# Attention in whole tiles with one modulation chunk a step, earlier output projections and an earlier wide ring

## The chip, the cores and the metric

The kernel runs on one NeuronCore of one Trainium2 chip. TensorE (PE) multiplies matrices into PSUM, VectorE (DVE) and ScalarE (ACT) work elementwise, GpSimd (POOL) and SyncE (SP) mostly issue DMA transfers. Each engine takes its own instructions in program order and waits on semaphores for the others. The metric is the device time of one execution in microseconds (us); lower is better. TensorE's clock is granted at one of two levels, 1.2 or 2.4 GHz; the profile gives the mean granted share of 2.4 GHz for a stretch.

## The reference, cut to what matters

Two layers over 640 tokens in five tiles of 128: four tiles of latent ("sample") tokens and one of context ("prompt") tokens. Every layer has a mixer, gated and added to the residual, and then a PEER mixer that picks 16 experts per head and token.

```python
# layer 0, second part of the mixer: windowed attention, one softmax over
# 128 cached keys, a band of +-128 latent keys and a learned sink
probs = jax.nn.softmax(jnp.concatenate(logits + [sink_logit], axis=-1), axis=-1)
# every layer: modulation rows from the condition, and PEER
mod = (jax.nn.silu(cond) @ p['w_mod'][l] + p['b_mod'][l])
sh1, sc1, g1, sh2, sc2, g2 = jnp.split(mod, 6, axis=-1)
x = x + g1 * y
h = rmsnorm(x, norm2_g) * (1 + sc2) + sh2
act = jax.nn.gelu(jnp.einsum('thkd,td->thk', u[eidx], xb))   # 16 rows u, v of 16384
out = jnp.einsum('thk,thkd->td', g * act, v[eidx])           # per token and head
```

There are 8 query heads in two key groups of four, 8 PEER heads, and 16 experts for each head and token. Layer 1's mixer is a bidirectional gated recurrence (RG-LRU) in place of the attention.

## The kernel before

The program runs in phases with a barrier between them: the first modulation chunks, the HGRN2 heads, the attention, and then one long phase, `trunk`, which holds everything from the output projection of layer 0 to the end.

**Attention.** The function `attention` loops over four query groups `g` and, inside each, over ten steps `s`, a step being one tile `b` and one key group `kv`. A step has a chain over four engines: TensorE's `logits` into PSUM (`L[kv]`); VectorE's masked maximum (line 934, `tensor_tensor_reduce`) and its negative (938, which counts `nm_done`); ScalarE's exponential and that of the sink (856, 858); VectorE's sum, reciprocal and scaling (945 to 949, `pn_done`); TensorE's transposes (1029); ScalarE's copy of them (864); TensorE's product with the values (1040). A step's stages are staggered over neighbouring steps. Tiles differ in width: the two middle sample tiles see 4 blocks of 128 keys, the first and last sample tile 3, the prompt tile 1. At the start of each `g` ScalarE copies the queries to `QG` (846), and at its end it copies the output of all five tiles (868).

**Modulation chunks in the same loop.** The remaining 20 chunks (`LATER`) of `w_mod`, 2 MB each, are multiplied in two parts for accuracy. Of each half of a chunk ScalarE makes the upper part `whi` (`high_half`, line 828), VectorE the rest `wlo` (`low_half`, 877), and TensorE multiplies both (`products`, 991: four matmuls for a half and a part). `finish` (885 to 894) adds the bias, and for a scale row the gain, and GpSimd stores the row to memory (813). `whi` and `wlo` have one buffer each, in two halves, so `low_half` of a chunk waits for `mlo_used`, TensorE's products with the same half of the chunk before. A half goes with each step, so that a tile has one chunk.

**The trunk.** PEER's work is a list of 1280 slots: 160 units (layer, head, tile) of 16 slots, one slot being one expert row of 8 KB for each of 128 tokens. GpSimd gathers a slot by an indirect DMA into a ring (1351), VectorE forms the dot product (`dot`, 1859), ScalarE its gelu (1440), a diagonal matrix of the weights is made (VectorE's `weight`, 1868), and TensorE accumulates (`accumulate`, 2190), which frees the ring's place. Each engine runs over the slots and, between them, takes other work from a generator `background()` whose `yield n` says "after slot n". That work is the output projection of each tile (`project`, 2103, eight steps of `k`), `residual` and `norm` on VectorE, `root_mean_square` and copies on ScalarE, transposes (`turn`), queries (`tile_query`, `query_step`) and `scores`, and in slots 512 to 640 the recurrence of layer 1. The routing of a unit (`route_a` to `route_d`) gives the indices for its gathers.

**The ring.** It has ten places (`RING`), of which six (`SMALL`) may be used while the other four hold the output weights `w_out`: in slots 0 to 63, and from slot 512 (`SAMPLE`) to 655. GpSimd waits at slot 64 (`INTERVAL`) for the fifth projection. In slots 512 to 639 (`made_by_act`) ScalarE makes the diagonals too, and takes the gelu of two slots in one instruction.

## Time and profile before

| | |
|---|---|
| median of 3 executions | 4273.33 us (4269.6 to 4282.84) |
| the profiled execution | 4282.77 us, span 4281.1 us, mean granted clock 0.834 |
| PE busy | 3030.0 us (71%) |
| DVE busy | 3128.3 us (73%) |
| ACT busy | 1290.1 us (30%) |
| POOL busy | 1533.1 us (36%) |
| DMA | 1494.40 MB, mean 349 GB/s |

The span is the time from the first to the last instruction of the profiled execution; its own device time is a little longer. Busy shares are means over stages with different limits, so they don't say by themselves what bounds a stage. In a timeline row the numbers are the start and the length in us, then the engine, the line of the kernel, the operation, what it writes and reads with shapes, and the count of merged instructions; a bracket tells the idle time before it and what ended it.

### The profile page before, as it was taken

To read this page: it belongs to the slowest core of one execution; us is meant where nothing else is said; L and a number is where in the kernel's file an instruction comes from. 1 tells how busy PE (TensorE), PEld (TensorE's weight loads), DVE (VectorE), ACT (ScalarE), POOL (GpSimd) and SP (SyncE) were. 2 spreads that over 40 slices of the span, in tenths; PEclk is the share of its full clock that TensorE was granted. 3 is DMA by queue.
4 is the path that set the end of the run, shared out by engine and by line. 5 is a ranking of instruction groups with operands and counts; after the bars stand their busy time and mean duration, and the time that the engine had idled before them with its cause. 6 is when DMAs were issued, how large, how long until landed. Compare 5 with 4: busy or idle time off the path is not lost.

```text
span 4281.1 us, 46950 instructions
## 1 busy us (share of the span) xinstructions
PE 3030.0 (71%) x15312; PEld 1099.2 (26%) x15312; DVE 3128.3 (73%) x7614; ACT 1290.1 (30%) x2949; POOL 1533.1 (36%) x1356
## 2 busy tenths in 40 slices
PE   5898877776766766766799777666666576666665
PEld 3665443221111211111233232121221212221110
DVE  3433874778888888888666667878769787778786
ACT  3332651222212222123476332232323322222111
POOL 0000101344444544444323334434344344434442
PEclk8999998987977878867899888789788898877777
DMA  4102536999999999999889889999999999999997
GB/s 159 43 28 95 197 139 231 344 377 426 426 426 427 422 416 425 410 419 416 322 313 334 327 312 406 426 398 422 384 406 411 390 424 426 427 419 422 426 421 320
DMA packets 229274, 1494.40 MB, mean 349 GB/s; under 512 B 26394, under 2 KB 49738, under 8 KB 56872
## 3 DMA queue, kind: packets, MB, share of 16 engines
q0 software_dynamic: 185792, 1342.45, 76.5%
q1 hardware_dynamic: 35364, 133.29, 8.3%
q10 hardware_dynamic: 7880, 15.76, 1.0%
q8 instruction: 116, 1.90, 0.2%
q14 instruction: 122, 1.00, 0.1%
HBM read 1488.02 MB, written 3.38 MB: 348 GB/s over the span
## 4 chain that ended last, share of the span: by engine, by line
DMA 27%; DVE 23%; PE 19%; issue 11%; ACT 4%; POOL 1%; DVEq 1%; ACTq 0%; POOLq 0%; SPq 0%
DMA trunk_ring<-in_uv,trunk_index 24%; PE trunk_acc L2190 10%; DVE trunk_ring L1859 5%; DVE trunk_diag L1868 3%; DMA trunk_wbuf<-in_w_lru 2%; POOL trunk_ring L1351 1%; PE trunk_qp L2103 1%; DVE trunk_onehot L1834 1%; DVE trunk_onehot L1830 1%; PE trunk_qp L2227 1%; DVE trunk_pick L1837 1%; DVE trunk_work L1795 1%; PE trunk_q L2227 1%; PE trunk_qp L2149 1%; DVE trunk_besti L1800 1%
## 5 line engine op out<-in xcount | busy, mean ns | idle before, releaser
L2190 PE MATMUL trunk_acc<-trunk_ring,trunk_diag 64*64 64x512 f32 x10240 | 1710.2, 768 | 1029.9 <-DVE trunk_diag L1868 946.8
L1351 POOL DMA_INDIRECT trunk_ring<-in_uv,trunk_index x1280 | 1497.0, 1170 | 2111.9 <-PE trunk_acc L2190 1940.4
L1859 DVE CUSTOM_DVE_ANT_0 trunk_ring<-trunk_ring,HY 128x1024 f32<-128x1024 f32 x1280 | 1561.4, 1222 | 511.8 <-DMA trunk_ring<-in_uv,trunk_index 489.3
L1440 ACT ACTIVATE trunk_acts<-trunk_dots 128x1 f32<-128x1 f32 (+1 forms) x1216 | 244.1, 203 | 2243.3 <-DVE trunk_dots L1859 2242.0
L2190 PEld LDWEIGHTS trunk_acc<-trunk_ring,trunk_diag 64*64 64x64 f32 x10240 | 342.6, 155 | 2217.2 <-DVE trunk_diag L1868 1891.8
L1868 DVE TENSOR_SCALAR trunk_diag<-ident,trunk_acts,trunk_gate 128x128 f32<-128x128 f32 x1152 | 395.1, 343 | 106.2 <-ACT trunk_acts L1440 106.2
L2149 PE MATMUL trunk_qp<-HT,trunk_wbuf 128*128 128x512 f32 x448 | 272.5, 692 | 0.0
L1440 ACT ACT_TABLE_LOAD x129 | 165.5, 1283 | 35.9 <-DVE trunk_dots L1859 33.7
L1432 ACT ACTIVATE trunk_tmp<-trunk_acc 64x512 f32<-64x512 f32 x264 | 155.3, 588 | 5.0 <-PE trunk_acc L2190 2.1
L2149 PEld LDWEIGHTS trunk_qp<-HT,trunk_wbuf 128*128 128x128 f32 x448 | 71.7, 201 | 211.4 <-issue 211.4
L2103 PE MATMUL trunk_qp<-trunk_ring,HY 128*128 128x512 f32 x224 | 109.3, 620 | 5.1 <-DMA trunk_ring<-in_w_out 3.0
L2142 PEld LDWEIGHTS trunk_q<-HT,trunk_wbuf 128*128 128x128 f32 x768 | 99.4, 209 | 32.3 <-issue 30.8
L426 POOL COPY hgrn_Vm<-hgrn_V 64x640 f32<-64x640 f32 x8 | 5.7, 715 | 278.2 <-ACT hgrn_V L456 278.0
L2227 PE MATMUL trunk_q<-HT,trunk_wbuf 128*128 128x128 f32 (+1 forms) x304 | 65.0, 376 | 56.4 <-DMA trunk_wbuf<-in_w_lru 56.4
L1859 DVE DVE_READ_ACCUMULATOR2_ANT trunk_dots<- 128x1 f32 x1280 | 104.4, 82 | 0.0
L2142 PE MATMUL trunk_q<-HT,trunk_wbuf 128*128 128x128 f32 x768 | 103.5, 295 | 1.1 <-ACT HT L1392 1.1
L1421 ACT ACT_TABLE_LOAD x80 | 102.6, 1283 | 1.4
L1876 DVE TENSOR_TENSOR trunk_tmp<-trunk_tmp,trunk_G 128x1024 f32<-128x1024 f32 x66 | 80.5, 1219 | 4.2 <-ACT trunk_tmp L1432 4.1
L1878 DVE TENSOR_TENSOR X<-X,trunk_tmp 128x1024 f32<-128x1024 f32 x66 | 80.8, 1225 | 2.3
L1792 DVE MAX8 trunk_best<-trunk_sc 128x8 f32<-128x128 f32 x160 | 39.4, 288 | 54.9 <-PE trunk_sc L2166 54.8
L580 PE MATMUL hgrn_D<-HT,hgrn_wfb 128*128 128x512 f32 (+1 forms) x256 | 72.5, 443 | 1.1 <-ACT HT L137 1.1
L877 DVE TENSOR_TENSOR att_wlo<-att_wm,att_whi 128x2048 fp32r<-128x2048 f32 x22 | 50.3, 2288 | 29.3 <-ACT att_whi L828 16.1
(334 smaller groups left out, 3295.2 us busy)
## 6 DMA issues: line engine op xcount, KB each, us to landing
trunk_wbuf<-in_w_q SPq DMA_DIRECT2D x24, 1024.0 KB, 8.9
att_wm<-in_w_mod SPq DMA_DIRECT2D x11, 2048.0 KB, 8.2
trunk_ring<-in_uv,trunk_index POOLq DMA_INDIRECT x1280, 16.5
watt<-in_w_mod SPq DMA_DIRECT2D x9, 2048.0 KB, 8.0
trunk_wbuf<-in_w_lru SPq DMA_DIRECT2D x16, 1024.0 KB, 14.8
trunk_wbuf<-in_w_rg SPq DMA_DIRECT2D x8, 1024.0 KB, 13.2
mod_wmod<-in_w_mod SPq DMA_DIRECT2D x3, 2048.0 KB, 13.9
hgrn_wqvg<-in_w_hgrn_qvg SPq DMA_DIRECT2D x4, 1536.0 KB, 6.5
```

The costliest lines, as they stand in the source:

```text
L1351: pool.indirect_dma_start(ring[:, slot, :], None, uv[:, :], bass.IndirectOffsetOnAxis(ap=index[:, u % 2, s:s + 1], axis=0), element_offset ...
L1421: act.activation(expo[:, :], top[:, :], ACT.Exp, bias=negtop[:, 0:1], accum_out=total[:, 0:1]).then_inc(exp_done, 1)
L1432: last = act.activation(tmp[r * HALF:(r + 1) * HALF, c * 512:(c + 1) * 512], acc[acc_of(u)][c * HALF:(c + 1) * HALF, r * 512:(r + 1) * 512 ...
L1440: act.activation(acts[:, j:j + n], dots[:, j:j + n], ACT.Gelu_apprx_tanh).then_inc(act_done, n)
L1859: dve.tensor_tensor_reduce(u_rows, u_rows, HY[:, b, :], 1.0, 0.0, ALU.mult, ALU.add, dots[:, j:j + 1]).then_inc(dot_done, 1)
L1868: dve.tensor_scalar(diag[:, g % NDIAG, :], ident[:, :], acts[:, j:j + 1], gate[:, u % 2, g % TOPK:g % TOPK + 1], ALU.mult, ALU.mult).then_ ...
L1878: dve.tensor_tensor(X[:, b, :], X[:, b, :], tmp[:, :], ALU.add).then_inc(added, 1)
L2103: last = pe.matmul(dst[:, lo:lo + 512], HY[:, b, k * P:(k + 1) * P], weights_of(k)[:, lo:lo + 512], start=(k == 0), stop=(k == KD - 1), sk ...
L2142: last = pe.matmul(q0[:, half * P:(half + 1) * P], wq[:, k * 2 * P + half * P:k * 2 * P + (half + 1) * P], HT[:, k, b * P:(b + 1) * P], st ...
L2149: return pe.matmul(qp[:, half * LS:(half + 1) * LS], wq[:, k * 2 * P + half * P:k * 2 * P + (half + 1) * P], HT[:, k, 0:LS], start=(k == 0 ...
L2190: last = pe.matmul(acc[acc_of(u)][c * HALF:(c + 1) * HALF, r * 512:(r + 1) * 512], diag[rows, g % NDIAG, rows], ring[rows, slot, D + c * 5 ...
L2227: last = pe.matmul(psum(i), w[:, k * 2 * P + c * P:k * 2 * P + (c + 1) * P], HT[:, k, tokens], start=(k == 0), stop=(k == KD - 1), skip_gr ...
```

## The change

**Attention** now runs over 20 steps `q`, a step being one tile with both key groups. VectorE does the two maxima, then both negatives together in a `scalar_tensor_tensor` and a `tensor_tensor`; ScalarE does two exponentials, one for both sinks, and copies both transposed tiles at once. `QG` is gone; the output is copied for each tile. A whole modulation chunk goes with each step: `high_half(q + 2)`, `low_half(q + 1)` and `finish(q)`, and TensorE's order in a step is the next tile's logits, the upper products of chunk q + 1, the lower products of chunk q, the values of tile q - 2, the transposes of tile q - 1. `L` and `LG` have one buffer a key group, so the next logits wait for `nm_done` of this tile. **Trunk:** the projections of tiles 2 to 4 move to earlier slots (the whole of tile 2 before the first slot), tile 0 is routed before tile 1's norm, the ring's four other places are open from slot 32 (`GROWS`), and each slot has a gelu of its own.

```diff
+                for q in range(STEPS + 3):
+                    if q < STEPS:
+                        g, b = divmod(q, NB)
+                        lo, hi = columns(b)
+                        c = slice(lo * P, hi * P)
+                        act.wait_ge(nm_done, q + 1)
+                        for kv in range(2):
+                            act.activation(PR[:, q % 2, kv, c], LG[:, kv, c], ACT.Exp, bias=nm[:, q % 2, kv:kv + 1],
+                                           accum_out=den[:, q % 2, kv:kv + 1])
+                        act.activation(es[:, q % 2, :], ns[:, q % 2, :], ACT.Exp).then_inc(exp_done, 1)
...
+                    if q + 2 < LATER:
+                        for p in range(2):
+                            high_half(q + 2, p)
...
+                for q in range(STEPS + 1):
+                    if q < STEPS:
+                        g, b = divmod(q, NB)
+                        lo, hi = columns(b)
+                        c = slice(lo * P, hi * P)
+                        wait_apart(dve, lg_done, q + 1)
+                        if q:
+                            dve.wait_ge(exp_done, q)
+                        for kv in range(2):
+                            r.add(dve.tensor_tensor_reduce(LG[:, kv, c], L[kv][:, c],
                                                            band[:, :, :].rearrange("p a k -> p (a k)")[:, c],
...
+                                                           SCALE, -3e38, ALU.add, ALU.max, mx[:, q % 2, kv:kv + 1]))
+                        r.wait()
+                        r.add(dve.scalar_tensor_tensor(out=nm[:, q % 2, :], in0=mx[:, q % 2, :], scalar=-1.0, in1=nsink[:, :, g],
+                                                       op0=ALU.mult, op1=ALU.min))
+                        r.wait()
+                        dve.tensor_tensor(ns[:, q % 2, :], nm[:, q % 2, :], sink[:, :, g], ALU.add).then_inc(nm_done, 1)
+                    if q >= 1:
+                        v = (q - 1) % 2
+                        lo, hi = columns((q - 1) % NB)
+                        c = slice(lo * P, hi * P)
+                        dve.wait_ge(exp_done, q)
+                        r.add(dve.tensor_tensor(rd[:, v, :], den[:, v, :], es[:, v, :], ALU.add))
+                        r.wait()
+                        r.add(dve.reciprocal(rd[:, v, :], rd[:, v, :]))
+                        r.wait()
+                        for kv in range(2):
+                            dve.tensor_scalar(PR[:, v, kv, c], PR[:, v, kv, c], rd[:, v, kv:kv + 1], None, ALU.mult).then_inc(pn_done, 1)
+                    if q + 1 < LATER:
+                        for p in range(2):
+                            low_half(q + 1, p)
+                    if q < LATER:
+                        finish(q)
...
+                def logits(q):
+                    g, b = divmod(q, NB)
+                    if q:
+                        pe.wait_ge(nm_done, q)
+                    for n, keys in spans(b):
+                        cols = keys.shape[1]
+                        for kv in range(2):
+                            rows = slice(kv * HD, (kv + 1) * HD)
+                            last = pe.matmul(L[kv][:, n * P:n * P + cols], QT[rows, g, b * P:(b + 1) * P], keys[rows, :],
                                              start=True, stop=True)
...
+                for q in range(STEPS + 2):
+                    if q + 1 < STEPS:
+                        logits(q + 1)
+                    if q + 1 < LATER:
+                        for p in range(2):
+                            products(q + 1, p, False)
+                    if q < LATER:
+                        for p in range(2):
+                            products(q, p, True)
+                    if q >= 2:
...
+                        for n in range(lo, hi):
+                            for kv in range(2):
+                                last = pe.matmul(O[q % 2][kv * HD:(kv + 1) * HD, :], values(b, n)[:, kv * HD:(kv + 1) * HD],
+                                                 PT[:, kv, n * P:(n + 1) * P], start=(n == lo), stop=(n == hi - 1),
+                                                 skip_group_check=True)
+                        last.then_inc(pv_done, 1)
...
     for g in range(SLOTS_IN_ALL):
-        if g < SB * TOPK or SAMPLE <= g < SPAN + TOPK:
+        if g < GROWS or SAMPLE <= g < SPAN + TOPK:
             allowed = range(SMALL)
...
-                    if g == INTERVAL:
+                    if g == GROWS:
                         pool.wait_ge(projected, NB)
...
-                def gelu(g, n=1):
-
-                    act.wait_ge(dot_done, g + n)
+                def gelu(g):
+                    act.wait_ge(dot_done, g + 1)
                     j = g % (2 * TOPK)
-                    act.activation(acts[:, j:j + n], dots[:, j:j + n], ACT.Gelu_apprx_tanh).then_inc(act_done, n)
+                    act.activation(acts[:, j:j + 1], dots[:, j:j + 1], ACT.Gelu_apprx_tanh).then_inc(act_done, 1)
...
-                    if not made_by_act(g):
-                        gelu(g)
-                    elif g % 2:
-                        gelu(g - 1, 2)
-                        weight(g - 1)
+                    gelu(g)
+                    if made_by_act(g):
                         weight(g)
```

```diff
                     load_row(G2, 0, 5, 0, g2_in)
                     root_mean_square(0)
                     store_turned(0, qp)
+                    store_first(0, 0)
+                    exponent(0)
                     root_mean_square(1)
-                    store_first(0, 0)
-                    store_turned(1, qp)
-                    exponent(0)
+                    store_turned(1, acc[1])
                     store_first(1, 1)
+                    yield 3
+                    root_mean_square(2)
                     yield 7
-                    root_mean_square(2)
+                    store_turned(2, acc[1])
                     yield 10
-                    store_turned(2, qp)
+                    store_first(2, 2)
                     yield 13
-                    store_first(2, 2)
-                    yield 23
                     root_mean_square(3)
-                    yield 26
+                    yield 16
                     store_turned(3, qp)
                     act.wait_ge(h_ready, SB)
                     rows_for(0, 1)
-                    yield 29
+                    yield 19
                     store_first(3, 3)
-                    yield 39
+                    yield 27
+                    root_mean_square(4)
+                    yield 31
+                    store_turned(4, qp)
+                    yield 41
                     store_query(0, 1, 0)
-                    yield 47
+                    yield 49
                     store_query(0, 1, 1)
-                    yield 56
-                    root_mean_square(4)
-                    yield 59
-                    store_turned(4, qp)
-                    yield 62
+                    yield 51
                     store_prompt(4, 0)
-                    yield 67
+                    yield 54
                     store_prompt(5, 1)
...
                     yield -1
                     residual(0, acc[0])
                     norm(0)
-                    residual(1, acc[1])
-                    norm(1)
                     r = route_a(0)
                     route_b(r)
                     route_c(r, 0)
                     route_d(r, 0)
-                    yield 6
+                    residual(1, acc[1])
+                    norm(1)
+                    yield 2
                     residual(2, qp)
-                    yield 8
+                    yield 4
                     norm(2)
-                    yield 22
+                    yield 12
                     residual(3, qp)
-                    yield 24
+                    yield 14
                     norm(3)
-                    yield 55
+                    yield 26
                     residual(4, qp)
-                    yield 57
+                    yield 28
                     norm(4)
...
                     if first:
-                        if u < 2:
-                            pe.wait_ge(gated, u + 1)
+                        if u == 0:
+                            pe.wait_ge(gated, 1)
+                        elif u == 1:
+                            pe.wait_ge(h_stored, 3)
...
                         project(0, acc[0], [2 * i, 2 * i + 1], resident)
                     project(1, acc[1], range(0, KD // 2), resident)
                     turn(0, qp)
-                    project(1, acc[1], range(KD // 2, KD), resident)
                     wq = piece(("q", 0, 0))
                     pe.wait_ge(h_stored, 1)
                     for half in range(2):
                         tile_query(0, wq, 0, half)
                     scores(0)
-                    turn(1, qp)
+                    project(1, acc[1], range(KD // 2, KD), resident)
+                    project(2, qp, range(0, KD), resident)
+                    pe.wait_ge(gated, 2)
+                    turn(1, acc[1])
                     pe.wait_ge(h_stored, 2)
                     for half in range(2):
                         tile_query(1, wq, 1, half)
-                    project(2, qp, range(0, KD // 2), resident)
-                    for k in range(KD // 2, KD):
-                        yield k - KD // 2
-                        project(2, qp, [k], resident)
-                    yield 9
-                    pe.wait_ge(gated, 3)
-                    turn(2, qp)
-                    for half in range(2):
-                        yield 11 + half
-                        pe.wait_ge(h_stored, 3)
-                        tile_query(2, wq, 2, half)
-                    yield from projections(3, 12)
-                    yield 25
+                    for k in range(KD):
+                        yield 3 + k
+                        if k == 0:
+                            pe.wait_ge(gated, 3)
+                        if k == 4:
+                            turn(2, acc[1])
+                        if k >= 6:
+                            pe.wait_ge(h_stored, 3)
+                            tile_query(2, wq, 2, k - 6)
+                        project(3, qp, [k], resident)
+                    yield 15
                     pe.wait_ge(gated, 4)
                     turn(3, qp)
-                    for half in range(2):
-                        yield 27 + half
-                        pe.wait_ge(h_stored, 4)
-                        tile_query(3, wq, 3, half)
+                    for k in range(KD):
+                        yield 17 + k
+                        if k < 2:
+                            pe.wait_ge(h_stored, 4)
+                            tile_query(3, wq, 3, k)
+                        project(4, qp, [k], resident)
+                    yield 30
+                    pe.wait_ge(gated, 5)
+                    turn(4, qp)
                     w1 = piece(("q", 0, 1))
                     for half in range(2):
                         for k in range(KD):
-                            yield 30 + half * KD + k
+                            yield 32 + half * KD + k
+                            if k == 0 and half == 0:
+                                pe.wait_ge(h_stored, 5)
                             last = query_step(w1, half, k)
                         last.then_inc(q_done, 1)
-                    for k in range(KD):
-                        yield 47 + k
-                        if k == 0:
-                            pe.wait_ge(q_stored, 2)
-                        project(4, qp, [k], resident)
-                    yield 58
-                    pe.wait_ge(gated, 5)
-                    turn(4, qp)
                     for half in range(2):
-                        yield 60 + half
-                        pe.wait_ge(h_stored, 5)
-                        last = tile_query(4, wq, 4, half)
+                        yield 48 + half
+                        tile_query(4, wq, 4, half)
                     for half in range(2):
-                        yield 63 + half
+                        yield 51 + half
                         last = tile_query(5, w1, 4, half)
```

## Rows read from the trace of the kernel before

**Rows 1.** Busy time by stage: stretch, its length, PE, PEld, DVE, ACT, POOL, clock, DMA.

```profile
422.00:640.00 218.00, 176.63 (x872) 100.98 (x872) 170.42 (x324) 129.37 (x209) 21.23 (x41) 0.91 0.48 170
700.00:803.00 103.00, 74.16 (x342) 26.16 (x344) 71.23 (x174) 25.64 (x58) 37.20 (x33) 0.83 0.86 317
...
1161.00:1244.00 83.00, 51.52 (x292) 12.52 (x284) 67.55 (x173) 17.81 (x50) 39.31 (x33) 0.77 1.01 427
2165.00:2230.00 65.00, 61.56 (x236) 23.14 (x240) 46.77 (x95) 43.54 (x87) 18.48 (x16) 0.95 0.86 314
2436.00:2492.00 56.00, 41.92 (x214) 16.84 (x216) 33.35 (x81) 19.95 (x52) 17.43 (x16) 0.85 0.83 310
```

**Rows 2.** Timeline of VectorE in the attention loop: start, length, operation.

```profile
604.50 0.67 DVE L885 TENSOR_TENSOR att_mrow<-att_A,att_mrow 2x512 f32<-2x512 f32 x1
...
606.63 0.69 DVE L934 CUSTOM_DVE_ANT_0 att_LG<-att_A,att_band 128x512 f32<-128x512 f32 x1
...
607.37 0.21 DVE L938 TENSOR_SCALAR att_nm<-att_mx,att_sink 128x1 f32<-128x1 f32 x1
...
608.28 2.28 DVE L877 TENSOR_TENSOR att_wlo<-watt,att_whi 128x2048 fp32r<-128x2048 f32 x1
610.49 0.68 DVE L934 CUSTOM_DVE_ANT_0 att_LG<-att_A,att_band 128x512 f32<-128x512 f32 x1
```

**Rows 3.** Timeline of TensorE in the same stretch of the attention loop.

```profile
603.70 0.48 PE L1013 MATMUL att_A<-att_QT,att_QG 64*128 64x128 f32 x2
...
604.77 1.10 PE L991 MATMUL att_A<-att_whi,cond 128*34 128x512 f32 x4
605.71 1.09 PE L991 MATMUL att_A<-att_wlo,cond 128*34 128x512 f32 x4
608.42 0.66 PE L1029 MATMUL att_A<-ident,att_PR 128*128 128x128 f32 x4 [1.62 <-DVE att_PR L949]
```

**Rows 4.** Timeline of TensorE where both key groups' logits follow each other.

```profile
482.40 0.50 PE L1013 MATMUL att_A<-att_CKT,att_QG 64*128 64x128 f32 x4 [1.42 <-ACT att_QG L846]
```

**Rows 5.** VectorE groups by shape from 422 to 640: busy, mean ns.

```profile
L934 DVE CUSTOM_DVE_ANT_0 att_LG<-att_A,att_band 128x384 f32<-128x384 f32 x16 | 8.9, 555 | 15.9 <-PE att_A L1013 15.7
...
L934 DVE CUSTOM_DVE_ANT_0 att_LG<-att_A,att_band 128x128 f32<-128x128 f32 x8 | 2.3, 287 | 0.1
```

**Rows 6.** Timeline of TensorE in a stretch at the lower clock.

```profile
623.22 1.92 PE L991 MATMUL att_A<-att_whi,cond 128*34 128x512 f32 x4
```

**Rows 7.** Timeline of TensorE at the trunk's start.

```profile
676.55 1.09 PE L2116 MATMUL trunk_qp<-ident,HY 128*128 128x128 f32 x8 [1.42 <-DVE HY L1773]
...
684.35 3.73 PE L2142 MATMUL trunk_q<-HT,trunk_wbuf 128*128 128x128 f32 x32
689.10 0.68 PE L2166 MATMUL trunk_sc<-trunk_keys,trunk_qS 128*128 128x128 f32 x4 [1.02 <-ACT trunk_qS L1406]
```

**Rows 8.** Timeline of ScalarE there.

```profile
677.68 1.02 ACT L1392 ACTIVATE HT<-trunk_qp 128x1024 f32<-128x1024 f32 x1 [3.96 <-PE trunk_qp L2116]
```

**Rows 9.** Timeline of VectorE there.

```profile
691.38 0.49 DVE L1792 MAX8 trunk_best<-trunk_sc 128x8 f32<-128x128 f32 x2
```

**Rows 10.** Timeline of GpSimd there: the first gather.

```profile
700.32 1.01 POOL L1351 DMA_INDIRECT trunk_ring<-in_uv,trunk_index  x1 [62.73 <-DVE trunk_index L1840]
```

**Rows 11.** Stretches of L1859 alone (two instructions a slot): VectorE, clock, DMA.

```profile
813.00:909.40 96.40, 39.34 (x64) 0.91 0.90 353
909.40:1080.50 171.10, 78.72 (x128) 0.81 1.01 426
```

**Rows 12.** ScalarE groups from 2044 to 2545: busy, mean ns.

```profile
L1440 ACT ACT_TABLE_LOAD x21 | 26.9, 1283 | 33.9 <-DVE trunk_dots L1859 33.7
```

**Rows 13.** Timeline of ScalarE inside the recurrence stretch.

```profile
2226.10 1.28 ACT L1440 ACT_TABLE_LOAD   x1
2227.40 0.20 ACT L1440 ACTIVATE trunk_acts<-trunk_dots 128x2 f32<-128x2 f32 x1
```

**Rows 14.** Timeline of TensorE there.

```profile
2228.48 3.69 PE L2190 MATMUL trunk_acc<-trunk_ring,trunk_diag 64*64 64x512 f32 x16 [3.25 <-ACT trunk_diag L1450]
```

More of the change, by code:

```diff
@@ L723, in half_of @@
             return slice(p * HALVES, (p + 1) * HALVES)
-        def chunk_at(eng, t):
-            lead = {"act": 4, "dve": 3}[eng]
-            j, p = divmod(t + lead, 2)
-            return (j, p) if 0 <= j < LATER else None
         def spans(b):
@@ L828, in high_half @@
                     act.activation(whi[:, half_of(p)], wm[i][:, half_of(p)], ACT.Copy).then_inc(mhi_done, 1)
-                for t in (-4, -3):
-                    high_half(*chunk_at("act", t))
+                for p in range(2):
+                    high_half(0, p)
                 act.wait_ge(projected, NB)
@@ L895, in finish @@
                                              op0=ALU.add, op1=ALU.mult).then_inc(mrow_done, 1)
-                def chunk_piece(t):
-                    if chunk_at("dve", t):
-                        low_half(*chunk_at("dve", t))
-                    if t >= 0 and t % 2 == 0:
-                        finish(t // 2)
                 dve.wait_ge(tables_in, 32)
@@ L921, in _ @@
                     if b < 2:
[L922 removed]
+                        low_half(0, b)
                 dve.wait_ge(mask_step, 3)
                 dve.wait_ge(sink_in, 16)
[L925 to L953 removed]
@@ new lines, in logits @@
+                def logits(q):
[7 more added lines that the diff above has]
+                            last = pe.matmul(L[kv][:, n * P:n * P + cols], QT[rows, g, b * P:(b + 1) * P], keys[rows, :],
+                                             start=True, stop=True)
+                    last.then_inc(lg_done, 1)
```

157 lines of the change are left out of this document (46 added, 111 removed).

## The prediction

> **What bounds the kernel now.** I read the page first, for the order of the stages, and then the busy time by stage [rows 1]. The reader is to see three kinds of stage. From 422 to 640 us, the attention with the modulation chunks, DMA moves only 170 GB/s and no engine is full: DVE works 170 of 218 us, PE 177. It is bound by a chain over several engines. In the steady trunk (the row 1161:1244) the DMA share is 1.01 at 427 GB/s: the gathers set the pace, and time saved on an engine there is worth nothing. Between these, at the start of the trunk (700:803) and in the slots where ScalarE makes the diagonals (2165:2230, 2436:2492), DMA stands at 310 to 317 GB/s, so that something else decides. The change touches just these three stages, and what it moves in them is passed on to the end, because the DMA-bound stretches behind only shift. I price each stage by itself.
>
> **Attention: the work per tile.** Now a tile and its chunk take two steps, and 20 tiles take 218 us, 10.9 us each [rows 1]. VectorE's own work for one half of a chunk and one key group can be read from start to start [rows 2]: 3.86 us from one maximum (606.63) to the next (610.49), of which `low_half` is 2.21; `finish` adds 2.13 once a chunk where there is a gain and, being three like operations, about 1.42 where there is none. So VectorE's floor is near 9.2 us a tile, and the change hardly lowers it: one of two negatives, sums and reciprocals goes (0.2 us or less each), the two maxima, scalings and `low_half`s stay. Staging of `QG` and the group ends go, an estimate of a few us in all.
>
> **Attention: the new wait.** What counts is the order. In the new program the next tile's logits wait for `nm_done` of this tile, and on TensorE's queue behind these logits stand the upper products of chunk q + 1 (8 matmuls), and only then the lower products of chunk q. `low_half(q + 1)` on VectorE overwrites `wlo`, so it waits for those lower products; behind it on VectorE are its second half, `finish(q)` and the next maxima, which give the next `nm_done`. That is a closed ring of waits which nothing in the program breaks, once per tile. Before, the logits of the next step wait for `nm_done` of the step before this one, so the products could run beside VectorE's work; 1.62 us of PE idle in a step is the trace of that slack [rows 3]. The ring, at full clock, for a tile with four key blocks:
> - logits of both key groups: 1.07, from 603.70 to 604.77, is one group [rows 3]. Two groups side by side cost no more: four matmul records of two groups take 0.50, two records of one group 0.48 [rows 3, 4].
> - 12 products, the upper eight and four lower: groups of four start 0.94 apart and the last takes 1.09, so 2.97 [rows 3].
> - two handovers between engines: 0.15, an estimate between nothing and the 0.2 of a small operation.
> - two `low_half`: 2 x 2.21 = 4.42; `finish` 1.42 [rows 2].
> - two maxima, the negative and the sink's term: 0.69 + 0.74 + 0.21 + 0.15 = 1.79, the last by the nearest small operation's size [rows 2].
>
> Sum 11.82; with a gain 12.53, in 6 of 20 chunks. A 384-wide tile saves 2 x 0.13 on the maxima [rows 2, 5] and some 0.2 on the logits: 11.35. The prompt tile (128 wide) saves 0.80 and 0.65: 10.4. Four groups of 2 x 11.82 + 2 x 11.35 + 10.4 give 227, and the six gains 4: 231 us in place of 218, +13. ScalarE (129 us busy of 218) and the weight loads (0.48 of DMA) stay under this ring.
>
> **Attention: the clock.** A step at the lower level: four products take 1.92 in place of 1.10 [rows 6, 3], so the ring's 12 are 2.5 longer and its logits some 0.6: +3.1. The granted clock is 0.91 with PE busy 81% of the time; a mean of two levels 1 and 0.5, so 18% at the lower one. In the new ring PE has 1.07 of logits, 16 x 0.235 of products, 1.3 of transposes (twice 0.66) and at most as much for the values: 7.4 of 11.8, 63%, in one piece with a pause behind it. The row nearest to that, 1161:1244 with 62%, has a clock of 0.77 [rows 1]. Slow steps raise PE's share again, so I take 0.82: 36% of the time, 6 of 20 steps, 6 x 3.1 = 19. The ends: as now or better (no more than +13 in all) and all at the lower level (20 x 3.1 = 62, so +75). Attention: +32.
>
> **Trunk start.** The query of tile 0 now starts as soon as its transposed copy is there, 677.68 + 1.02 = 678.70, not at 684.35; the scores then end 5.7 earlier than 689.78, and the routing no longer waits for tile 1's norm until 691.38 (1.6 more) [rows 7 to 9]. So the first gather comes about 7 us before 700.32 [rows 10]. But the first gelu stands on ScalarE behind the copies of tile 1, and these on TensorE behind the whole of tile 2's projection, so the first accumulation comes some 3 us later than now; six gathers fill the ring meanwhile and pass quickly. In slots 0 to 31 VectorE gets one residual and norm more (5 us) and TensorE four steps of a projection more (8 us); each has 29 to 32 us of idle time in 103 [rows 1]. I take slot 32 to come where it comes now, 7 us more or less.
>
> In slots 32 to 63 the ring has ten places. Now these slots take 96.4 us at 353 GB/s, and afterwards 426 are moved [rows 11]. At 426 they would take 96.4 x 353 / 426 = 80, so 16 is the most that can be won there; VectorE's floor is near it, with 39 us of dots [rows 11], the diagonals and two routings. I take 15. Early trunk: -15, between -2 and -27.
>
> **Single gelus in slots 512 to 639.** 64 instructions of 0.2 us more. In the recurrence stretch PE works 61.6 of 65 us [rows 1], so a diagonal that comes earlier is worth nothing there, but at one place in 16 slots PE stands 3.25 us for ScalarE's diagonals [rows 14], and there a gelu between two groups of the recurrence costs two more table loads of 1.28 [rows 13] ahead of the second diagonal: +1.3, four times, 5 us. Of the table loads in front of gelus there are 21 in this stage [rows 12]; I count some eight pairs more, hidden elsewhere. The trace shows the gelu 0.02 us behind the end of the load [rows 13]. The Trainium skill (ScalarE: Activation LUTs, What ACT_TABLE_LOAD costs) counts 2.66 us for a switch, with a drain, and asks to group calls by table set, which speaks against single gelus; the row doesn't show the second half, and by the page this place would cost 10 in place of 5. From slot 592 on, PE has 14 us idle in 56 and DMA 310 GB/s [rows 1]: there an even slot need no longer wait for its odd neighbour's dot, which at a norm is late by the norm's two passes and a dot, an estimate of 4 us; two such places in each of three tiles, and a third of them won: -8. Together -3, from -15 to +10.
>
> **Sum.** +32 - 15 - 3 = +14. On the profiled execution's own 4282.8 us that is 4297; it lies 9 us above the median of the runs, 4273.3, and carried over to that the forecast is 4287. A measurement here tells some 0.3%, 13 us, from no change, so the forecast lies just beyond that.
>
> **Rivals.**
> 1. The clock in attention stays at 0.91 (18% of the time, 3 slow steps, 9 us): +22 - 18 = +4, 4277. For it: the longest run of products is unbroken. Against it: 62% busy goes with 0.77 [rows 1].
> 2. The clock falls further, 10 to 20 slow steps: +44 to +75 less 18, 4299 to 4330. The Trainium skill (TensorE: Matmul & The Clock Gate, Part 1: The HAM clock gate) calls the throttled state the default which activity lifts; the two rows of clock and share agree.
> 3. The other side: the early ring pays more than I grant. If slots 0 to 31 also run at 426 GB/s in place of 317, that is 103 x (1 - 317 / 426) = 26 more, 41 in all; with attention at +22 the sum is -22, 4251. It decides against my forecast once the dot of slot 64 comes over 30 us earlier after the trunk's first load. Against it: until slot 32 the ring still has six places, and projections stand between accumulations.
> 4. The change doesn't do what it says: the ring of waits is loose and attention keeps 218: -18, 4255. Only a wrong reading of the queue would do that.
>
> **Chances.** Forecast (sum +8 to +26) 0.48, of it 0.28 slower and 0.20 within 0.3%; rival 1 0.18, of it 0.15 within and 0.03 faster; rival 2 0.20, slower; rival 3 0.10 and rival 4 0.04, faster but for 0.02. Slower 0.48, within 0.37, faster 0.15. The range of 8 in 10 leaves out the far half of rival 2 and the best of rivals 3 and 4: 4256 to 4316.
>
> **What would show it.** In the profile after: VectorE's `low_half` waiting for TensorE's products in nearly every step, some 2 to 3 us; 11.4 to 12.5 us between first maxima of neighbouring tiles at full clock; the attention stage 20 to 45 us longer; the first gather about 7 us earlier after the trunk's first load; 80 to 84 us for slots 32 to 63; slots 512 to 639 unchanged within 15. Wrong would be the prediction if the products got ahead of VectorE, if the ring of six held slots 0 to 31 back by more than 7 us, or if ScalarE came to bound the recurrence.

## The result, and the profile after

The changed kernel takes 4298.15 us (median of 6 runs) against 4275.47 us before, ratio 1.0051 with a 95% interval of 1.0036 to 1.0066: slower by half a per cent, 15 to 28 us. The profiled executions stand closer together, 4290.94 and 4282.77 us, because the one is the quickest of its six runs and the other lies at the upper end of its own; the stages below are compared between these two.

The sequence of the stages is read first. Busy time by stage of the changed kernel (stretch, its length, PE, PEld, DVE, ACT, POOL, clock, DMA share, GB/s): the attention, the trunk's start from the same 56.6 us behind its first load as in [rows 1], slots 32 to 63, and two stretches of slots 512 to 639.

```profile
418.00:685.00 267.00, 165.34 (x877) 89.44 (x878) 161.92 (x284) 118.88 (x182) 21.23 (x41) 0.77 0.39 141
746.20:849.20 103.00, 82.96 (x411) 33.83 (x409) 70.85 (x168) 26.42 (x58) 29.17 (x29) 0.92 0.83 309
860.10:942.80 82.70, 66.28 (x376) 22.21 (x368) 66.94 (x173) 19.30 (x54) 38.70 (x33) 0.90 1.01 426
2199.00:2264.00 65.00, 60.43 (x231) 22.68 (x230) 46.18 (x95) 47.82 (x93) 18.72 (x16) 0.97 0.84 311
2475.00:2531.00 56.00, 43.51 (x221) 16.23 (x221) 38.28 (x83) 28.63 (x74) 21.32 (x20) 0.80 0.96 365
```

The attention is about 50 us longer, its granted clock fell from 0.91 to 0.77, and no engine works more than before [rows 1]: VectorE 162 us in place of 170, TensorE 165 in place of 177. So the stage got longer by waiting. The waits of VectorE in it say for what (line, waited for, us in total, times, longest), first the same wait in the kernel before, then the two of the changed kernel, of which the second lies ahead of the first maximum:

```profile
DVE att_wlo L877 <- PE att_A L991: 19.0, 14, 4.0
```

```profile
DVE att_wlo L872 <- PE att_A L986: 94.1, 19, 6.0
DVE att_LG L926 <- PE att_A L998: 15.5, 1, 15.5
```

The first `low_half` of 19 chunks waits for the lower products of the chunk before, 5 us each. This is the wait that the prediction named. How a step comes to its length is seen where the first two steps follow each other, on TensorE:

```profile
424.63 0.49 PE L998 MATMUL att_A<-att_QT 64*128 64x128 f32 x4 [1.64 <-DVE att_ns L933]
425.70 2.04 PE L986 MATMUL att_A<-att_whi,cond 128*34 128x512 f32 x8
427.59 2.01 PE L986 MATMUL att_A<-att_wlo,cond 128*34 128x512 f32 x8
436.38 0.80 PE L998 MATMUL att_A<-att_QT 64*128 64x128 f32 x4 [6.78 <-DVE att_ns L933]
438.39 2.78 PE L986 MATMUL att_A<-att_whi,cond 128*34 128x512 f32 x8
441.01 2.02 PE L986 MATMUL att_A<-att_wlo,cond 128*34 128x512 f32 x8
```

on VectorE:

```profile
428.80 4.49 DVE L872 TENSOR_TENSOR att_wlo<-att_wm,att_whi 128x2048 fp32r<-128x2048 f32 x2 [4.22 <-PE att_A L986]
434.63 0.69 DVE L926 CUSTOM_DVE_ANT_0 att_LG<-att_A,att_band 128x512 f32<-128x512 f32 x1
436.17 0.16 DVE L933 TENSOR_TENSOR att_ns<-att_nm,att_sink 128x2 f32<-128x2 f32 x1
442.21 4.49 DVE L872 TENSOR_TENSOR att_wlo<-watt,att_whi 128x2048 fp32r<-128x2048 f32 x2 [4.83 <-PE att_A L986]
```

and in the busy time of the same stretches (columns as above):

```profile
424.60:429.60 5.00, 4.97 (x28) 2.43 (x28) 0.81 (x1) 3.19 (x7) 0.00 (x0) 1.00 0.00 0
429.60:436.30 6.70, 0.00 (x0) 0.00 (x0) 6.57 (x11) 3.82 (x2) 0.52 (x1) 0.77 0.32 78
436.30:439.90 3.60, 3.52 (x16) 2.09 (x17) 1.01 (x5) 1.61 (x5) 0.00 (x0) 0.50 1.00 429
439.90:442.90 3.00, 3.00 (x14) 1.38 (x13) 0.69 (x1) 0.00 (x0) 0.52 (x1) 0.98 0.04 12
```

The ring of the prediction is there link by link: TensorE's logits and twelve products (424.63 to 428.80), then VectorE's two `low_half`s, `finish`, maxima and sink term (to 436.33), then the next logits. In step 0 TensorE has clock 1.00 (2.4 GHz); 1.08 us go by to the first product and 3.09 from there to `low_half`. Then it stands still for 6.78 us, and its next 3.6 us run at 0.50 (1.2 GHz): 2.01 to the first product (438.39) and 3.82 to `low_half` (442.21). The step after that first one takes 13.41 us in place of 11.49. All 18 steps behind step 0 begin like this: a pause of 3.9 to 6.8 us and logits at the lower level.

In the trunk, from the first load on (689.63, before 643.41): the first gather, on GpSimd,

```profile
738.92 1.01 POOL L1342 DMA_INDIRECT trunk_ring<-in_uv,trunk_index  x1 [55.26 <-DVE trunk_index L1827]
```

comes 49.3 us behind the load in place of 56.9 [rows 10]. Behind it, by the dots' starts: slot 32 at 170.5 us (before 169.8), slot 64 at 253.2 (266.1), slot 128 at 418.5 (437.3), slot 512 at 1398.2 (1416.3), slot 592 at 1710.1 (1723.4), slot 640 at 1854.0 (1891.1), the end at 3599.6 (3637.7). So the trunk won 38 us: 18 at its start, and 19 in slots 512 to 639 by losing 5 and winning 24.

### The profile page after: what moved, and what is told of

Read it like the earlier page. It is cut to its first block, busy times and chain, and to the rows that moved or that the text cites. A ratio compares the mean times of both kernels' runs of the same rounds, so it can differ in the third digit from the quotient of the medians.

```text
span 4289.2 us, 46930 instructions
## 1 busy us (share of the span) xinstructions
PE 3000.6 (70%) x15312; PEld 1077.3 (25%) x15312; DVE 3118.8 (73%) x7575; ACT 1313.6 (31%) x2999; POOL 1538.7 (36%) x1356
## 4 chain that ended last, share of the span: by engine, by line
DMA 26%; DVE 22%; PE 19%; issue 11%; ACT 5%; POOL 1%; DVEq 1%; ACTq 0%; POOLq 0%
DMA trunk_ring<-in_uv,trunk_index 24%; PE trunk_acc L2179 9%; DVE trunk_ring L1846 5%; DVE trunk_diag L1855 3%; DMA trunk_wbuf<-in_w_lru 2%; PE trunk_qp L2090 1%; PE trunk_qp L2216 1%; PE trunk_q L2129 1%; POOL trunk_ring L1342 1%; PE trunk_q L2216 1%; PE trunk_acc L2216 1%; DVE trunk_onehot L1821 1%; DVE trunk_onehot L1817 1%; DVE trunk_pick L1824 1%; DVE trunk_tmp L1863 1%
## 5 line engine op out<-in xcount | busy, mean ns | idle before, releaser
L1430 ACT ACTIVATE trunk_acts<-trunk_dots 128x1 f32<-128x1 f32 x1280 | 256.8, 202 | 2221.2 <-DVE trunk_dots L1846 2217.6
L998 PE MATMUL att_A<-att_QT 64*128 64x128 f32 (+1 forms) x128 | 26.9, 516 | 85.1 <-DVE att_ns L933 85.1
L809 POOL DMA_DIRECT2D scratch_mod_rows<-att_mrow x20 | 10.4, 519 | 208.7 <-DVE att_mrow L884 161.0
```

What stands on the lines that cost most here:

```text
L1430: act.activation(acts[:, j:j + 1], dots[:, j:j + 1], ACT.Gelu_apprx_tanh).then_inc(act_done, 1)
```

## The experiments

Seven kernels were run. Each ratio is against executions of the kernel before on the same chip (their median 4277.8 us for trunk_only, gelu_pairs, fill_18 and low_first, 4275.0 for the other three). The two columns of stages are from the profiled execution of each: from the first maximum of the attention to the trunk's first load, and from there to the end. Ahead of the first maximum kernels with the same code differ by up to 8 us (423.1 to 431.2), which is why the attention is counted from it.

| kernel | median us | ratio to before [95%] | attention | trunk |
|---|---|---|---|---|
| before | 4275.5 | | 215.6 | 3637.7 |
| after | 4298.2 | 1.0051 [1.0036, 1.0066] | 266.5 | 3599.6 |
| trunk_only | 4242.6 | 0.9917 [0.9901, 0.9934] | 215.7 | 3598.3 |
| gelu_pairs | 4312.5 | 1.0084 [1.0069, 1.0099] | 267.4 | 3614.6 |
| grows_64 | 4302.4 | 1.0062 [1.0048, 1.0076] | 267.4 | 3613.3 |
| fill_18 | 4263.3 | 0.9971 [0.9960, 0.9981] | 238.4 | 3596.7 |
| upper_last | 4240.7 | 0.9921 [0.9906, 0.9937] | 215.5 | 3588.7 |
| low_first | 4201.0 | 0.9828 [0.9810, 0.9847] | 172.6 | 3599.0 |
| low_first_mix | 4198.0 | 0.9816 [0.9803, 0.9830] | 171.4 | 3596.9 |

**trunk_only: the trunk's part alone.** The edit leaves out every hunk of the diff that is in the attention; the rest is the diff as shown.

> The kernel before with the changed trunk (early projections, ring of ten from slot 32, single gelus) and the attention as it was. If the stages add, this takes away the 46 us that the attention lost and keeps the 38 us that the trunk won: 4275 - 38 = 4237 us, ratio 0.991. Rival: part of the trunk's gain is only room that the later start of the trunk gave it (weights that landed during the longer attention); then the trunk wins 20 us or less and the time is above 4255 us.

Measured: 35 us faster by the ratio. Its attention is that of before and its trunk that of the changed kernel, within 1.3 us each. The stages add, and the trunk's gain does not hang on the longer attention: the rival falls. The change was two changes, one of -35 to -39 us and one of about +51.

**fill_18: TensorE's pause filled.**

```
                         last.then_inc(tp_done, 1)
+                    if 1 <= q < STEPS - 1:
+                        for _ in range(18):
+                            pe.matmul(A[3][HD:P, 0:P], ident[:, HD:P], ident[:, :], start=True, stop=True)
```

> The changed kernel with 18 matmuls of no use (64 x 128 out of the identity, into a part of a PSUM bank that nothing reads) on TensorE behind each tile's transposes, 4 of the 5.6 us for which it waits there for VectorE. Theory: each of 18 steps starts its logits and first products at clock 0.50 because TensorE stood still before, and this costs 1.6 to 2 us a step; with the pause filled the clock stays up, the step is the 11.5 to 12.3 us that step 0 shows, and attention is some 33 us shorter: 4265 us, granted clock in the stage 0.95 or more. Rival: the low clock is no part of the ring's length, or the filling delays the logits as much as it saves: 4290 to 4305 us.

Measured: 35 us faster than the changed kernel by the medians, 28 in the attention of the profiled execution. The stage's busy time, and TensorE in one step:

```profile
421.00:661.00 240.00, 209.14 (x1529) 145.63 (x1526) 162.04 (x284) 119.15 (x182) 21.25 (x41) 0.96 0.43 158
```

```profile
591.08 4.14 PE L1036 MATMUL att_A<-ident 128*64 128x128 f32 x36
595.15 0.49 PE L998 MATMUL att_A<-att_CKT,att_QT 64*128 64x128 f32 x4
596.01 2.04 PE L986 MATMUL att_A<-att_whi,cond 128*34 128x512 f32 x8
597.89 2.02 PE L986 MATMUL att_A<-att_wlo,cond 128*34 128x512 f32 x8
```

The clock is 0.96 with work that nothing needs, and in 14 of the 19 steps logits and products have the lengths of step 0 again; these steps took 10.7 to 12.5 us. The other five took 13.1 to 13.9, with logits at 0.50 to 0.72: one stands ahead of the first filling, behind a pause of 6.78 us, the others behind what is left of the pause, 2.05 to 2.25 us. Such a rest doesn't settle the level: behind 2.22 us two steps began like this (columns as above).

```profile
500.70:502.20 1.50, 1.45 (x13) 0.80 (x13) 0.98 (x4) 1.47 (x5) 0.00 (x0) 0.74 0.95 404
573.50:574.60 1.10, 1.05 (x13) 0.89 (x14) 1.03 (x4) 1.07 (x3) 0.00 (x0) 1.00 0.94 402
```

So the clock is part of the ring's length. It does not explain all: with most steps at the full clock the stage is still longer than before (238.4 us against 215.6).

**upper_last: four products in the ring in place of twelve.**

```
+                    if q < LATER:
+                        for p in range(2):
+                            products(q, p, True)
                     if q + 1 < LATER:
                         for p in range(2):
                             products(q + 1, p, False)
-                    if q < LATER:
-                        for p in range(2):
-                            products(q, p, True)
```

> The changed kernel with one exchange on TensorE: behind the logits of tile q + 1 come first the lower products of chunk q, then the upper products of chunk q + 1. The ring of waits stays closed but has four products in it in place of twelve. Theory: a step is maxima 1.76 + logits + four products + 5.83 of VectorE; at the half clock 1.76 + 2.0 + 1.9 + 5.83 = 11.5 in place of 13.4 us, 19 steps, 36 us: 4262 us; if the clock stays up 1.76 + 1.07 + 0.94 + 5.83 = 9.6 us, 72 us: 4226 us. Rival: what counts is TensorE's whole work in a step, or VectorE's, and the order of the products changes nothing: 4290 us or more.

Measured: 51 us less in the attention, 57 by the medians, between the two ends of the theory, since five steps had their logits at the full clock (9.0 to 10.1 us) and the others took 10.1 to 12.3. VectorE does the same work and TensorE the same products; what left the ring is what was won. The wait shrank with it:

```profile
DVE att_wlo L872 <- PE att_A L986: 38.3, 16, 3.3
```

The rival, that TensorE's whole work in a step counts or VectorE's, falls.

**low_first: the ring opened.**

```
                 for q in range(STEPS + 2):
+                    if q < LATER:
+                        for p in range(2):
+                            products(q, p, True)
                     if q + 1 < STEPS:
                         logits(q + 1)
                     if q + 1 < LATER:
                         for p in range(2):
                             products(q + 1, p, False)
-                    if q < LATER:
-                        for p in range(2):
-                            products(q, p, True)
```

> The changed kernel with TensorE's lower products of chunk q put ahead of the logits of tile q + 1, and these ahead of the upper products. If the closed ring of waits sets the step, it is open now: VectorE's own 5.83 (two low_half and finish) + 1.49 (maxima to the sink's term) + 1.3 (sums, reciprocal, two scalings) us remain, 8.6 to 9.3 us a step in place of 13.4, and 256 us of attention become 180 to 195: 4298 - 70 = 4228 us, ratio 0.989. Rival: the pause of the clock or the longer step with two key groups sets the period whatever the order; then above 4280 us.

Measured: 97 us faster than the changed kernel and 1.7% faster than before, more than expected. The lower products need nothing from this tile's `nm_done`; in front of the logits they run while VectorE still makes the maxima. The stage, and VectorE's waits in it:

```profile
418.00:592.00 174.00, 141.02 (x879) 75.40 (x878) 160.51 (x284) 117.75 (x183) 21.25 (x41) 0.93 0.60 217
```

```profile
DVE att_LG L926 <- PE att_A L998: 15.5, 1, 15.5
DVE att_wlo L872 <- ACT att_whi L824: 1.8, 3, 1.3
```

The wait of 94.1 us for the products is gone, all of it. VectorE is busy for 160.5 of 174 us and so is the bound now: steps of 7.2 to 9.4 us. The clock came back to 0.93 without filling; with the ring TensorE's pauses, 3.9 to 6.8 us in the changed kernel, shrank to at most 2.64, and 16 of the 19 steps have their logits at 0.99 or more. The exchange costs no instruction.

**gelu_pairs: the gelus of slots 512 to 639 in pairs again.**

```
...
-                    gelu(g)
-                    if made_by_act(g):
-                        weight(g)
+                    if not made_by_act(g):
+                        gelu(g)
+                    elif g % 2:
+                        gelu(g - 1, 2)
+                        weight(g - 1)
+                        weight(g)
```

> The changed kernel with the gelus of slots 512 to 639 again in pairs. From the two traces the single gelus won 19 us between the dots of slots 512 and 640 (5 lost before slot 592, 24 won behind it), so 4298 + 19 = 4317 us. By the prediction's own term they are worth 3 us: 4301 us. Rival to both: the gain behind slot 592 comes from the schedule ahead of it and not from the gelus; then no change within 5 us.

Measured: 14 us slower than the changed kernel, so the single gelus are worth some 14. With an interval of 6 us either way on each ratio that is more than 3, but 19 isn't excluded. The dots of slots 512 to 592 span 300.6 us with pairs and 311.9 with single ones, those of 592 to 640 167.5 and 143.9. The kernel before, with pairs and the old schedule, takes 167.7 for the latter, so the rival falls. In the first stretch the table loads in front of gelus, pairs and then single ones (line, operation, count, busy and mean ns, idle before):

```profile
L1430 ACT ACT_TABLE_LOAD x14 | 18.0, 1283 | 3.2 <-DVE trunk_dots L1849 3.0
```

```profile
L1430 ACT ACT_TABLE_LOAD x22 | 28.2, 1283 | 0.4
```

With four more in front of other functions there are 52 loads in place of 40, 15.4 us of ScalarE. The price stands at four places, the eight slots from 536, 552, 568 and 584 on, each 2.6 us longer with single gelus: 10.5 of the 11.3 us. There ScalarE leaves the recurrence's functions for a gelu more often, with a load each way, nine or ten loads in place of seven in the eight slots; one of these turns:

```profile
2245.84 0.69 ACT L1482 ACTIVATE trunk_ring<-trunk_qp,trunk_chan 128x512 f32<-128x512 f32 x1 [1.03 <-PE trunk_qp L2235]
2246.55 1.28 ACT L1430 ACT_TABLE_LOAD   x1
2247.84 0.20 ACT L1430 ACTIVATE trunk_acts<-trunk_dots 128x1 f32<-128x1 f32 x1
...
2248.89 1.28 ACT L1491 ACT_TABLE_LOAD   x1
```

In the eight slots from 552 on it is busy for 36.0 of 38.4 us in place of 32.2 of 35.9, so that here it comes near to being the bound. By the price of a switch in the Trainium skill, 2.66 us with a drain (ScalarE: Activation LUTs, What ACT_TABLE_LOAD costs), the 12 loads would make 32 us of ScalarE, an estimate; in the trace a load takes 1.28 us and the next activation starts 0.01 us behind it. In the second stretch, with 12 loads either way, TensorE's and VectorE's groups, pairs and then single gelus:

```profile
L2182 PE MATMUL trunk_acc<-trunk_ring,trunk_diag 64*64 64x512 f32 x360 | 58.6, 776 | 42.5 <-ACT trunk_diag L1440 42.5
L1849 DVE CUSTOM_DVE_ANT_0 trunk_ring<-trunk_ring,HY 128x1024 f32<-128x1024 f32 x49 | 58.7, 1223 | 36.8 <-DMA trunk_ring<-in_uv,trunk_index 36.2 <-DVE trunk_besti L1790 0.5
```

```profile
L2179 PE MATMUL trunk_acc<-trunk_ring,trunk_diag 64*64 64x512 f32 x376 | 57.0, 710 | 26.4 <-ACT trunk_diag L1440 26.4
L1846 DVE CUSTOM_DVE_ANT_0 trunk_ring<-trunk_ring,HY 128x1024 f32<-128x1024 f32 x48 | 57.7, 1223 | 24.3 <-DMA trunk_ring<-in_uv,trunk_index 23.6 <-DVE trunk_besti L1787 0.5
```

TensorE waits 16 us less for ScalarE's diagonals, and VectorE 13 less for the gathers, which find a free ring place sooner (GpSimd waits 86.5 us for accumulations in place of 107.5): 367 GB/s over the stretch in place of 322. TensorE's waits shrink where a norm stands and just behind it, once in 16 slots; in slots 616 to 623, pairs and then single gelus:

```profile
2485.79 3.69 PE L2182 MATMUL trunk_acc<-trunk_ring,trunk_diag 64*64 64x512 f32 x16 [6.00 <-ACT trunk_diag L1440]
2495.51 3.69 PE L2182 MATMUL trunk_acc<-trunk_ring,trunk_diag 64*64 64x512 f32 x16 [6.03 <-ACT trunk_diag L1440]
...
2502.94 2.70 PE L2182 MATMUL trunk_acc<-trunk_ring,trunk_diag 64*64 64x512 f32 x16 [2.03 <-ACT trunk_diag L1440]
```

```profile
2475.67 1.99 PE L2179 MATMUL trunk_acc<-trunk_ring,trunk_diag 64*64 64x512 f32 x8 [2.45 <-ACT trunk_diag L1440]
2480.79 1.98 PE L2179 MATMUL trunk_acc<-trunk_ring,trunk_diag 64*64 64x512 f32 x8 [3.14 <-ACT trunk_diag L1440]
2483.43 1.98 PE L2179 MATMUL trunk_acc<-trunk_ring,trunk_diag 64*64 64x512 f32 x8 [0.66 <-ACT trunk_diag L1440]
...
2489.34 1.09 PE L2179 MATMUL trunk_acc<-trunk_ring,trunk_diag 64*64 64x512 f32 x8 [0.65 <-ACT trunk_diag L1440]
```

A pair's second dot no longer holds back the first one's diagonal, and 14.1 us of waits became 6.9. In the eight slots between two such places TensorE waits 1.1 us more than with pairs. Of the 24 us, 16 are won in the eight slots from each norm on and 8 in the others.

**grows_64: the ring of ten from slot 64 on, the projections early.** The edit is `GROWS = 64` in place of 32.

> The changed kernel with the ring of ten from slot 64 on again, in place of 32; the early projections stay. Theory of the prediction: the ring is what shortens slots 32 to 63 from 96 to 83 us, so these slots go back to some 96 us and the time to 4298 + 13 = 4311 us. Rival: the projections and norms that no longer stand in these slots are what shortens them; then 4300 us and 83 to 86 us for the slots.

Measured in the trace: slots 32 to 63 take 93.9 us in place of 82.7, at 378 GB/s.

```profile
866.80:960.70 93.90, 68.59 (x380) 22.34 (x376) 67.97 (x173) 19.55 (x54) 43.18 (x37) 0.88 0.96 378
```

The ring is worth 11 us there, and the early projections 2. By the medians the kernel lost only 4 us, with intervals of 6 us either way on each ratio, so the runs bear out the stretch but can't confirm its size in the whole; the profiled execution, 4311 us, is the slowest of its five, the other four took 4302 to 4304. Of the 6.0 us that the changed kernel wins between slots 64 and 128 (165.2 us against 171.2 before) 5.4 stay with the ring put back (165.8), so they come from the rest of the early trunk.

**low_first_mix: pairs in the recurrence, single gelus behind it.**

```
...
-                    gelu(g)
-                    if made_by_act(g):
-                        weight(g)
+                    if not SAMPLE <= g < SAMPLE + 5 * TOPK:
+                        gelu(g)
+                        if made_by_act(g):
+                            weight(g)
+                    elif g % 2:
+                        gelu(g - 1, 2)
+                        weight(g - 1)
+                        weight(g)
```

> The kernel with the lower products first (4201 us), and gelus in pairs in slots 512 to 591 (the recurrence), single from 592 on. From the traces with pairs and with single gelus: the recurrence slots take 300.6 us with pairs and 311.9 with single ones, the slots 592 to 639 167.5 with pairs and 143.9 with single ones. If these two add as parts: 4201 - 11 = 4190 us, ratio 0.980. Rival: the eleven us come back in the slots behind (the gathers wait there anyhow): 4198 to 4203 us.

Measured: 3 us less than low_first, which a measurement can't tell from nothing; the rival named this time, 4198 to 4203. In the trace slots 512 to 591 take 307.9 us in place of low_first's 314.5, and 592 to 639 146.0 in place of 144.0, so that 2 us come back behind. The expectation was read from single executions: over all nine kernels the four places of ScalarE's loads take 150.8 to 152.1 us together with single gelus and 140.3 to 140.9 with pairs, but the other slots of the stretch 158.9 to 163.3 and 159.7 to 167.6. The price of the single gelus is the same everywhere; most of what took it back here lies in those other slots, which vary by as much. It beats both kernels, but so does low_first, by as much.

## Why the prediction was right in its outcome and where it was not

The forecast was 4287 us, slower, with 4256 to 4316 as its range; 4298 lies in it, on the forecast side. On the profiled executions the terms gave +13 where the sum had +14, and that is luck: attention cost 19 us more than forecast, and slots 512 to 639 brought 16 more and the early trunk 3, so the errors cancelled. Two of the prediction's own signs failed with them: attention got 51 us longer (20 to 45 were named) and slots 512 to 639 changed by 19 (within 15).

1. **The new wait: right, and priced right.** The closed ring is there in every step, and opening it (low_first) removes all of the wait. Its links at the full clock, as step 0 shows them: logits 1.08 (1.07 forecast), products 3.09 (2.97), two `low_half` and `finish` 5.83 (5.84) or 6.55 with a gain (6.55), maxima to the next logits 1.49 to 1.76 (1.79 and a handover). From the steps of fill_18 at the full clock, without gains 10.8 to 11.7 us by the shapes of the two tiles, 19 steps and six gains of 0.71 come to 219 us from first to last maximum; before they take 208.7. That is +10 where the working had +13. The wait itself was to be 2 to 3 us a step; it is 5.0 in the changed kernel, the slow start of each burst included, and 3.4 in fill_18.
2. **The clock in attention: the failed step.** The working had 6 of 20 slow steps at +3.1, 19 us. The changed kernel takes 256.4 us from first to last maximum, so the clock costs 256.4 - 219 = 37. Both factors were wrong: 18 of 19 steps are slow, but by about 2.1 us each, since the level comes back within the burst (at 439.90 above) and only logits and half of the products run slow. The level itself was near: 0.82 forecast, 0.77 measured, which is also the clock of the row with 62% busy [rows 1], this stage's share (165 of 267). The step that failed turned a share of time at the lower level into as many whole slow steps. The low time isn't spread: it lies on the pause and on the start of each burst, and the start is what stands in the ring. The products of the stage show it, upper and lower ones:

```profile
L986 PE MATMUL att_A<-att_whi,cond 128*34 128x512 f32 x160 | 64.0, 570 | 0.9 <-ACT att_CKT L836 0.9
L986 PE MATMUL att_A<-att_wlo,cond 128*34 128x512 f32 x160 | 42.1, 405 | 0.8 <-DVE att_wlo L872 0.8
```

   The upper ones come first and take 570 ns, the lower ones behind them 405; full speed is left for the values and transposes, which nothing in the ring waits for. Rival 2, 10 to 20 slow steps, described the attention; its +44 to +75 holds the measured +51, and its total, 4299 to 4330, did not hold 4298, because the trunk won more. The Trainium skill has the case (TensorE: Matmul & The Clock Gate, HAM oscillation — how this bites in real kernels): a loop of short bursts with a long wait for DMA between them starts every burst at the lower level. The trace agrees for a wait on VectorE, with 6.78 us of pause ahead of 3.6 us at 0.50; read so, the page would have put the low level at every step's start. Behind the last maximum the stage also takes 3.2 us more (10.05 against 6.84); no term had it.
3. **Early trunk: right.** First gather 7.6 us earlier (7 forecast), slot 32 at +0.7 (0 ± 7), slots 32 to 63 in 82.7 us (80 to 84) at a DMA share of 1.01, by slot 64 -12.9 (-15) and by slot 128 -18.9. The 6 us behind slot 64 stood in no term. grows_64 confirms the cause of the ring's part within the stretch.
4. **Single gelus: mis-sized at both ends.** Forecast +5 and -8, measured +10.5 and -23.6, some -13 where -3 stood. The four places and the longer wait of TensorE there are as forecast (from 3.25 to 4.6 us, +1.35), but the working charged only this wait, and each place lengthened the stretch by 2.6 us, with ScalarE busy there for 36.0 of 38.4. The price that the working quotes from the Trainium skill (ScalarE: Activation LUTs, What ACT_TABLE_LOAD costs) gives 10 for these places, near the 10.5 measured, but through a drain that the trace doesn't show. Behind slot 592 the two places in each tile are there too, at 4.3 to 6.0 us with pairs where the working had 4, and about half of TensorE's waits were won where it took a third; the 8 us won between these places had no term. The other slots of 512 to 591 took 5.8 us less than before, but they vary by 8.6 between kernels, so this isn't shown to come from the change.

The terms as measured: attention +51, early trunk -18, slots 512 to 639 -19, -1 to the end: +13 on the profiled executions, of which 5 are hidden by a first maximum that came earlier, and 15 to 28 by the runs.

## What to carry to other kernels

When two loops are merged into one step, list for each engine's queue what stands between a wait and the instruction that the other engine waits for: here twelve products stood in a closed ring in which none had to be, and moving the eight lower products of a step ahead of the logits turned +0.5% into -1.7% without any work saved. Price the start of a burst at TensorE's lower level where a pause like those here, 3.9 to 6.8 us, stands ahead of it; a mean clock says how much time is slow, not whose. And try a change's parts apart: this one held a gain of 35 us that its other part hid.

## What the runs showed of the hardware

TensorE's useless work made the kernel faster: 324 filling matmuls (two records each), 75 us in all, took 28 to 35 us off the time, by the granted clock (0.77 to 0.96). The pauses that the attention before had, at most 2.69 us and 1.62 in [rows 3], went with a clock of 0.91; pauses of 3.9 to 6.8 us went with half clock at the start of every burst. And a gather ring that waits for its consumer answers to a delay of one instruction: with the gelu of an even slot no longer held for its odd neighbour, DMA moved 367 GB/s in place of 322 in slots 592 to 639.
